# Multiplying ones on TensorE ahead of its waits at stage borders

**Profiler page.** The page is one execution under the profiler, slowest core; times in us unless marked ns, Lnnn a source line. Parts: engine busy times, 40 slices in busy tenths (PEclk is TensorE's granted clock), DMA queues, the critical chain, the costliest instruction groups (busy, mean ns, idle before and its releaser), DMA issues.

```text
span 3210.0 us, 41149 instructions
## 1 busy us (share of the span) xinstructions
PE 3034.0 (95%) x16748; PEld 2620.6 (82%) x16748; DVE 1963.4 (61%) x2080; ACT 1622.5 (51%) x1748; POOL 33.1 (1%) x32
## 2 busy tenths in 40 slices
PE   8989999999989999998889988889999999999997
PEld 6879998877879998877878878778888878888886
DVE  5456665555457665455665466654685577558888
ACT  4447654445446654444434444343564466446775
POOL 0000000000000000000200001000000000000000
PEclk9999999999999999998999989989999999999999
DMA  6534445544534444543135532155685477457995
GB/s 232 191 138 158 143 171 182 197 166 170 192 141 153 145 171 175 196 159 138 69 112 189 191 109 78 40 225 188 220 326 202 170 275 285 180 189 299 363 353 211
DMA packets 84848, 601.23 MB, mean 187 GB/s; under 512 B 9408, under 2 KB 10176, under 8 KB 13120
## 3 DMA queue, kind: packets, MB, share of 16 engines
q1 hardware_dynamic: 80928, 586.75, 49.8%
q10 hardware_dynamic: 3744, 11.95, 1.0%
HBM read 597.61 MB, written 1.05 MB: 186 GB/s over the span
## 4 chain that ended last, share of the span: by engine, by line
PE 88%; DVE 7%; ACT 3%; issue 1%; DMA 0%; ACTq 0%; DVEq 0%; SPq 0%
PE actb L518 50%; PE acc L518 24%; PE dveb L518 12%; DVE wl L1922 2%; ACT wh L1252 2%; PE dveb L652 1%; PE dveb L695 1%; PE dveb L613 1%; DVE x L1967 0%; PE acc L813 0%; DVE U L2501 0%; DVE ht L1981 0%; DVE mix_r L2157 0%; ACT mix L1284 0%; DVE nrm L2034 0%
## 5 line engine op out<-in xcount | busy, mean ns | idle before, releaser
L1922 DVE TENSOR_TENSOR wl<-raw,wh 128x2048 fp32r<-128x2048 f32 x407 | 933.0, 2293 | 621.3 <-ACT wh L1252 618.3
L518 PE MATMUL actb<-wh,x 128*128 128x512 f32 (+2 forms) x3888 | 1106.4, 366 | 15.9 <-DVE wl L1922 9.6
L1252 ACT ACTIVATE wh<-raw 128x2048 fp32r<-128x2048 f32 x407 | 778.1, 1913 | 517.4 <-PE acc L518 284.4
L518 PEld LDWEIGHTS actb<-wh,x 128*128 128x128 f32 x3888 | 705.6, 189 | 133.5 <-DVE wl L1922 10.2
L518 PE MATMUL actb<-wl,x 128*128 128x512 f32 (+1 forms) x1944 | 707.9, 364 | 0.0
L518 PE MATMUL acc<-wh,x2m 128*128 128x512 f32 x2104 | 687.2, 396 | 10.4 <-DVE mix_r L2157 5.5
L518 PEld LDWEIGHTS acc<-wh,x2m 128*128 128x128 f32 x2104 | 395.2, 188 | 92.0 <-issue 6.6
L1922 DVE TENSOR_TENSOR wl<-mix,wh 128x2048 fp32r<-128x2048 f32 x150 | 343.8, 2292 | 175.1 <-ACT wh L1252 172.0
L518 PEld LDWEIGHTS actb<-wl,x 128*128 128x128 f32 x1944 | 368.7, 190 | 56.0
L518 PE MATMUL acc<-wl,x2m 128*128 128x512 f32 x1052 | 410.2, 390 | 0.0
L1252 ACT ACTIVATE wh<-mix 128x2048 fp32r<-128x2048 f32 x150 | 287.5, 1917 | 175.5 <-PE acc L518 90.4
(11 more groups left out here) (371 smaller groups left out, 2814.3 us busy)
## 6 DMA issues: line engine op xcount, KB each, us to landing
raw<-stream SPq DMA_DIRECT2D x293, 1024.0 KB, 4.8
mix<-experts SPq DMA_DIRECT2D x150, 1024.0 KB, 4.8
raw<-experts SPq DMA_DIRECT2D x114, 1024.0 KB, 4.8
gain<-rows_w ACTq DMA_DIRECT2D x16, 512.0 KB, 4.2
mix<-const ACTq DMA_DIRECT2D x1, 1216.0 KB, 5.4
ht<-x_t SPq DMA_DIRECT2D x1, 1024.0 KB, 6.6
mix<-gmlp_w ACTq DMA_DIRECT2D x2, 512.0 KB, 5.9
out<-ht SPq DMA_DIRECT2D x2, 512.0 KB, 2.6
```

The costliest lines, as they stand in the source:

```text
L518: return pe.matmul(out, lhs, rhs, start=start, stop=stop, skip_group_check=True)
L1252: go(wh[:, d * SLAB:(d + 1) * SLAB], raw_at(m), ACT.Copy).then_inc(S["hi_done"], c.one("hi_done"))
L1922: TT(wl[:, d:d + SLAB], raw_at(m), asf(wh[:, d:d + SLAB]), ALU.subtract).then_inc(S["lo_done"], c.one("lo_done"))
```

**Old kernel.**

- median of 3 runs: 3210.31 us (3209.12 to 3210.39)
- profiled execution: 3211.78 us, its span 3210.0 us
- TensorE matmul busy: 3034.0 us, 95%, 16748 instructions
- TensorE weight load busy: 2620.6 us, 82%
- VectorE busy: 1963.4 us, 61%
- ScalarE busy: 1622.5 us, 51%
- mean granted clock of TensorE: 0.973 of full
- DRAM traffic: 601.23 MB, mean 187 GB/s

**Task.**

```python
def hybrid_layer(h, ...):            # first block, twice
    h = h + 0.5 * swiglu(rmsnorm(h, ffn1_norm), ...)      # 1024 -> 2752 -> 1024
    u = rmsnorm(h, mix_norm); z = u @ w_in                # mLSTM heads, gates, attention
    h = h + merged @ w_out
    h = h + 0.5 * swiglu(rmsnorm(h, ffn2_norm), ...)
    return h + sigmoid(rmsnorm(h, ple_norm) @ ple_gate_w) * (p_i @ ple_proj_w)

def second_block(x, ...):            # twice
    mix = token_mixer(x, ...)        # gated delta rule, dilated attention, spatial gate
    x = layer_norm(ALPHA * x + mix, ...)
    f = swiglu_2(x, ...) if layer == 0 else moe_swiglu(x, ...)   # 8 experts, top 2
    x = layer_norm(ALPHA * x + f, ...)
```

**Change tried.** A new function `keep_warm(bank, n)` issues n matmuls of `ones` (128x128 by 128x256, float32) into a bank that the next products overwrite. It is called at the borders of stages, ahead of a wait for `u_ready`, `x2_ready`, `sw_ready`, `logits_out`, `sel_ready` or `setup_in`. So that a bank is at hand, `unit(...)` moves ahead of the wait in `turn_block` and in `route`. The program of no other engine changes.

```diff
--- before.py
+++ after.py
@@ -604,30 +604,39 @@
                             m.then_inc(S["acc_full"], 1)
                 m.then_inc(S["slab_used"], 1)
 
-            def turn_block(src, b):
+            def keep_warm(bank, n):
+
+                for _ in range(n):
+                    mm(bank[:, 0:T], ones[:, 0:P], ones[:, 0:T], True, True)
+
+            def turn_block(src, b, warm=0):
 
                 for dh in range(2):
+                    bank = unit("dve", "x2_ready")
+                    if dh == 0:
+                        keep_warm(bank, warm)
                     pe.wait_ge(S["u_ready"], c.next("u_ready"))
-                    bank = unit("dve", "x2_ready")
                     for j in range(4):
                         m = pe.transpose(bank[:, j * P:(j + 1) * P],
                                          src[:, b, dh * 512 + j * P:dh * 512 + (j + 1) * P], c1("ident"))
                     m.then_inc(S["t_full"], 1)
 
-            def turn_tokens(src, blocks=2):
+            def turn_tokens(src, blocks=2, warm=(0, 0)):
                 c.align()
                 for b in range(blocks):
-                    turn_block(src, b)
-
-            def ffn(src, chunks, last=WIDE):
-
-
-                turn_tokens(src, 1)
+                    turn_block(src, b, warm[b])
+
+            def ffn(src, chunks, warm, last=WIDE):
+
+
+                turn_tokens(src, 1, (warm[0],))
 
                 def gate_up(k):
                     w = [slab(), None]
                     for b in range(2):
                         bank = unit("act", "h_mul")
+                        if k == 0 and b == 0:
+                            keep_warm(bank, warm[1])
                         for i in range(KT):
                             if k == 0 and i % 4 == 0:
                                 pe.wait_ge(S["x2_ready"], c.next("x2_ready"))
@@ -676,6 +685,7 @@
                         last = b == BLOCKS[i] - 1
                         bank = unit("act", "h_mul")
                         if k % CHUNKS == 0 and b == 0:
+                            keep_warm(bank, 9 if i == 0 else 0)
                             pe.wait_ge(S["x2_ready"], c.next("x2_ready", 2 * BLOCKS[i]))
                         for f in range(KT):
                             if b == 0 and f == 4:
@@ -765,7 +775,8 @@
                     for dh in range(2):
                         scatter(EXPERTS - 1, t, dh, unit("dve", "sc_done") if t else acc[:, 2 + dh, :])
 
-            def small_weights(bank):
+            def small_weights(bank, warm):
+                keep_warm(bank, warm)
                 pe.wait_ge(S["sw_ready"], c.next("sw_ready"))
                 pe.wait_ge(S["x2_ready"], c.next("x2_ready", 4))
                 for k in range(KT):
@@ -775,10 +786,10 @@
                 m.then_inc(S["dve_full"], 1)
 
             def layer1(l):
-                ffn(u3, CHUNKS, LAST)
-
-                turn_tokens(u3)
-                small_weights(unit("dve", "dve_free"))
+                ffn(u3, CHUNKS, (0, 1) if l else (0, 10), LAST)
+
+                turn_tokens(u3, 2, (4, 9))
+                small_weights(unit("dve", "dve_free"), 3)
 
                 def query_sums(bank, g):
 
@@ -933,7 +944,7 @@
                 for j in range(4):
                     pe.wait_ge(S["x2m_ready"], c.next("x2m_ready"))
                     row_tiles(x2mv, 2 * j, j == 0, j == 3)
-                ffn(u3, CHUNKS, LAST)
+                ffn(u3, CHUNKS, (1, 1), LAST)
 
                 c.align()
                 pe.wait_ge(S["psplit_ready"], c.next("psplit_ready"))
@@ -944,7 +955,7 @@
                         for f in range(2):
                             m = by_tokens(bank, psv, f, b, w, f * D + dh * 512, 512, f == 0, f == 1)
                         m.then_inc(S["act_full" if 2 * b + dh < 3 else "slab_used"], 1)
-                    turn_block(u3, b)
+                    turn_block(u3, b, (7, 3)[b])
                 pe.wait_ge(S["x2_ready"], c.next("x2_ready", 4))
                 for j in range(4):
                     row_tiles(x2v, 2 * j, j == 0, j == 3)
@@ -1043,7 +1054,7 @@
 
                 first = c.get("dve_unit")
                 assert first % 2 == 0 and c.get("act_unit") % 2 == 0
-                small_weights(unit("dve", "dve_free"))
+                small_weights(unit("dve", "dve_free"), 3 if l else 11)
                 project("dve", "conv_done")
                 project("dve", "conv_done")
                 pe.wait_ge(S["rows_ready"], c.next("rows_ready"))
@@ -1189,12 +1200,12 @@
                         if b:
                             m.then_inc(S["slab_used"], 1)
                 if l == LAYERS - 1:
-                    turn_tokens(ht3)
+                    turn_tokens(ht3, 2, (14, 11))
                     route()
                     moe()
                 else:
-                    ffn(ht3, CHUNKS)
-                    turn_tokens(ht3)
+                    ffn(ht3, CHUNKS, (14, 7))
+                    turn_tokens(ht3, 2, (4, 16))
 
             def route():
 
@@ -1206,16 +1217,18 @@
                     m = mm3(bank[0:EXPERTS, 0:T], swh[:, o:o + EXPERTS], swl[:, o:o + EXPERTS],
                             x2v[:, 0, k, :], x2v[:, 1, k, :], k == 0, k == KT - 1)
                 m.then_inc(S["dve_full"], 1)
+                bank = unit("dve", "top_logits")
+                keep_warm(bank, 3)
                 pe.wait_ge(S["logits_out"], c.next("logits_out"))
-                bank = unit("dve", "top_logits")
                 for t in range(2):
                     m = pe.transpose(bank[:, 8 * t:8 * t + 8], rt[0:EXPERTS, 512 + t * P:512 + (t + 1) * P],
                                      c1("ident", EXPERTS, 0, EXPERTS))
                 m.then_inc(S["dve_full"], 1)
                 c.add(("seen", "x2_ready"), 4)
 
+                bank = unit("dve", "dve_free")
+                keep_warm(bank, 7)
                 pe.wait_ge(S["sel_ready"], c.next("sel_ready"))
-                bank = unit("dve", "dve_free")
                 sel = comb[:, 16:32]
                 mm(bank[:, 0:8], t2("causal"), sel[:, 0:8], True, True)
                 mm(bank[:, 8:16], ones[:, 0:P], sel[:, 0:8], True, False)
@@ -1224,10 +1237,11 @@
                 mm(bank[:, 16:24], ones[:, 0:P], sel[:, 8:16], False, True).then_inc(S["dve_full"], 1)
 
             pe.wait_ge(S["setup_done"], c.at("setup_done", 1))
+            keep_warm(dveb[:, 0, :], 12)
             pe.wait_ge(S["setup_in"], 32)
             for l in range(layers1):
                 layer1(l)
-            turn_tokens(ht3)
+            turn_tokens(ht3, 2, (1, 5))
             if layers2:
                 pe.wait_ge(S["tab_in"], 16)
             for l in range(layers2):
```

**Effect.** Run time went up by 0.99%.

The changed kernel takes 3241.64 us, median of 4 runs (3239.98 to 3243.0), against 3209.97 us for the kernel before on the same chip (4 runs, 3209.12 to 3210.39). The ratio is 1.0099, interval [1.0081, 1.0116]: slower by about 1%. The forecast was 3235, in a range of 3215 to 3249. The profiled execution took 3241.47 us, its span is 3239.7 us.

A forecast was written before the change was run, and what follows sets the result against it. TensorE, holding 88% of the chain that ended last, was taken to bound the kernel. Terms of 32.4 us lost and 7.5 won gave net +24.9, forecast 3235 us set against the median, range 3215 to 3249.

The forecast's parts named there:

- The price: One product of ones, plain float32, takes 0.434 us at 2.4 GHz and 0.87 us at 1.2 GHz.
- The start's twelve: Twelve products after setup, before the first transposes: 10.4 us at 1.2 GHz, delaying these a microsecond at worst; cost 0.
- five places that I called late: Start, behind ffn1, entering second block, after dense ffn, last border with experts: ones cost time there, 32.4 us lost.
- The start: Ten ones in the first gate_up begin only after DVE's split of the slab ends the pause: +4.3 us.
- Behind ffn1: Nine ones before block 1 stand behind the pause, three ahead of small_weights partly hide: 3.9 us per layer, +7.8.
- Entering the second block: Second kind of layer: five ones follow the bank (3.0 us), eleven come behind the table load (4.8 us): +7.8.
- after the dense ffn: Sixteen ones before block 1 with 1.5 us of pause left, partly won back, plus three ahead of small_weights: +4.9 us.
- last border: Last layer's turn, routing and experts: fourteen ones without pause, eleven, seven, three, and nine behind the experts' slab: +7.6 us.
- The gains: Work behind hidden ones runs at 2.4 GHz: embeddings -3.9, three short stretches -2.1, dense ffn -1.5; 7.5 us won.
- the three short stretches: After both embeddings and at ffn1 of layer 1: 12.61 us busy at 1.2 GHz, a third of 6.3 won, -2.1.
- The rival with all late ones at 1.2 GHz: All 69 late products run at 1.2 GHz, 0.434 us more each: +45 us, 3255; 10%.
- The fast rivals: Clock never falls: 56.4 us won, net -18.7, 3192, 5%. Only touched stretches won: +1.7, 3212, 5%.

The follow-up runs named there:

- late-only kernel: Changed kernel with only the ones that come behind the wait ending the pause, against the kernel before: 3251.21 us, ratio 1.0125.
- e6: Changed kernel with 18 instead of 9 ones ahead of block 1 behind ffn1, both layers: 3248.25 us, ratio 1.012 to the kernel before.
- e4: Changed kernel with about the same counts (165 products) placed where each pause begins: 3185.75 us, ratio 0.9928 to the kernel before.
- e7: Kernel with ones placed ahead, plus more ones in pauses it leaves empty: 3169.57 us, ratio 0.9874 to the kernel before.
- e5: Kernel with ones placed ahead, every count zero, so only its order of waits: 3210.19 us, ratio 1.0004 to the kernel before.

**Why the prediction was right.**

**The base.** TensorE bounds, and a loss at a border reaches the end: yes. The lateness of 29.7 us in the table stands unchanged over the whole experts' part.

**The price.** 0.434 us for a product: nine more cost 3.94 us (0.438 each), and the ones at 703.70 start every 215 ns. By the Trainium skill ("TensorE: Matmul & The Clock Gate", section "Back-to-back issue gap"), whose formula gives 109 ns for 256 columns, nine would take 1.0 us, an estimate. For float32 operands no run here bears that out.

**The start's twelve.** I put them at 10.4 us at worst and the delay at a microsecond. From 1.21 that ends at 11.6, 2.4 us behind the transposes' start, so my own bound was wrong. They took 7.9 us and cost nothing.

**The order of waits, the deciding step.** Each of the five places that I called late is late in the trace, with the releaser that I named ahead of the ones (split, copy, table load), and the moved order costs nothing by itself. The late-only kernel carries the loss, and nearly the same counts put ahead turn it into a gain. This step is shown.

**The start (+4.3, measured +5.0).** I had priced the ten at the high clock and left room only towards less, on the thought that the work before would raise it. In the changed kernel 13.42 to 20.25 lies at 1.2 GHz, so the clock had fallen within the pause of 5.58 us, before the ten began. They take 6.4 us, and the work behind them gets 1.25 back.

**Behind ffn1 (+7.8, +8.9).** Layer 0 came out at 3.7, layer 1 at 5.2 on the same instructions. The ones are about as long in both (6.3 and 6.6 us). The larger part of the difference is in the kernel before: the 24 products behind the transposes took 5.05 us in layer 0 and 4.26 in layer 1 (933.92 to 938.18), since there the clock rose at 937.1. There was 0.8 us less to give back. I had read "layer 1 alike" without comparing this.

**Entering the second block (+7.8, +8.8), after the dense ffn (+4.9, +5.7), last border (+7.6, +8.0).** Right in kind, and each a little too small. At 1468.36 the five take 4.4 us up to the transposes, all at the low clock, and these still take 1.79 us there: the 0.9 that I gave back for them did not come. The eleven at 1480 take 6.9 us for 4.8, and of this part came back behind them, where I had put nothing. The fourteen at 2097 delay block 0's transposes by 6.0 us, 6.1 forecast.

**The gains (-7.5, together -6.5 in the table).** Embeddings -3.6 for -3.9, dense ffn -1.5 for -1.5. Of the three short stretches, the one at ffn1 of layer 1 gave 1.4, and the two behind the embeddings gave nothing: 716.56 to 719.98 and 1440.19 to 1443.60 lie at 1.2 GHz still. The pause of 2.04 us ahead of them has no ones in it, but that alone does not decide it: e6 has the same ones and the same pause at this place, only 5.3 us later, and ran the matmuls behind it at 2.4 GHz. So did e4 at its first embedding. What decides between the two is not separated by any run here. The changed kernel, then e6:

```profile
716.56:719.98 3.42, 3.42 (x10) 2.64 (x9) 1.38 (x2) 2.10 (x3) 0.00 (x0) 0.50 0.03 11
```

```profile
721.48 0.50 PE L518 MATMUL acc<-wh,x 128*128 128x512 f32 x1 [2.04 <-DVE x L1981]
...
721.48:726.94 5.46, 5.46 (x24) 4.53 (x25) 2.46 (x2) 2.52 (x3) 0.00 (x0) 1.00 0.08 29
```

**The sum.** +24.9 forecast; +29.7 from trace to trace and +31.7 in the medians, as the profiled execution of the kernel before was 1.8 us above its median. The five late places make 36.4 for 32.4. The term that I undersized is the price of late ones: I took 0.434 us a product nearly everywhere, and everywhere but ahead of routing they start at the low clock. They last 6.4 for 4.3 at the start, 6.3 and 6.6 for 3.9 behind ffn1, 6.9 for 4.8 ahead of the small weights, 5.3 for 3.9 at the experts. The work behind them got part of this back (1.25 at the start, 1.8 at the experts), more than I had counted, and the two errors offset each other. Five parts off the same way look like a bias; each is at most 1.1 us, read from single traces. The rival with all late ones at 1.2 GHz (+45) was too dark. At its places 32.1 us of ones ran at the low clock, which is 16 us above the high clock's price, where it had 30 and I had 10. The 4.5 us that I held against it are a mean: the three short stretches are 3.4, 3.4 and 6.8 us long. Of the 18 instructions at 213.42 (6.3 us, 3.9 at the high clock) about three fifths ran at the low one (2.4 us above the high clock's price, 0.434 each).

**The fast rivals.** What they described, the clock held up throughout, did not happen here because the idle time lies in front of the ones; with the ones ahead of the waits (e4) twelve stretches at 1.2 GHz were left for eighteen. e7 shows that most of it can be had: 40 us of the 56.4 that I had put on it.

**What to carry to other kernels.**

Filler hides only if it stands in front of the wait that ends the pause. Find in the trace which semaphore that is (the bracket on the first real instruction), and put the filler ahead of every wait the engine does before it, in a buffer that is not itself waited for. Where a pause ends on the bank that the filler would use, take another bank. Then look at the trace of the new kernel: idle time in front of the filler is the sign that it is late, idle time behind it that it fits. It is worth the trouble where the engine is the bound: filling pauses was worth 1.3% here.

**What the runs showed of the hardware that I had not expected.**

Half-filled pauses keep a little over half of the gain (13 of 24 us). The same border in two layers, with the same instructions and counts, cost 3.7 and 5.2 us.

The level of the clock at one place is not fixed by the instructions there. Behind the first layer's embedding the changed kernel has 3.4 us at 1.2 GHz, and e6, the same as the changed kernel here but 5.3 us later, has none. Of the kernels without ones, the one before has 6.8 us at 1.2 GHz at ffn1 of layer 1 (735.7 to 742.6), and e5 has 3.4 (737.7 to 741.1). A forecast for one border is therefore uncertain by a microsecond or two, whatever its instructions.

The whole effect of the clock was larger than I would have thought from its mean of 0.973: 40 us of 3210. The Trainium skill ("TensorE: Matmul & The Clock Gate", section "What's actually happening") puts the ramp below 1% of a typical kernel's span; here 1.26% [1.11, 1.41] was won back, in a kernel with many short pauses of TensorE rather than one start.
